# Query heads transposed in pairs, last head tiles at lower steps, attention-output transposes between two groups of matmuls

### Which function is being tuned?

```
x = x + 0.5 * swiglu_1(rmsnorm(x))               # D 1024, D_FF 2816
h = rmsnorm(x)
q_lat, kv_lat, k_rope, xc, gB, gC, gates = split(h @ w_in)
q = rope(rmsnorm_per_head(rmsnorm(q_lat) @ w_uq))     # 8 heads of 64 + 32 (rotary)
k = rope(rmsnorm_per_head([rmsnorm(kv_lat) @ w_uk, k_rope]))
v = rmsnorm(kv_lat) @ w_uv
y_a = causal_softmax(q k^T / sqrt(96)) v @ w_proj_attn
y_b = (gB * conv3(gC * xc)) @ w_proj_conv
x = x + (sigmoid(gA) * y_a + sigmoid(gb) * y_b) @ w_out
x = x + 0.5 * swiglu_2(rmsnorm(x))               # x: 16 x 2048 x 1024, float32
```

### What does the change do?

The q heads are kept in two blocks, the 64 plain columns of all heads and then the 32 rotary columns of all heads. Six transposes of 128 columns (two plain parts of 64 or four rotary parts of 32 each) replace eight of 96; the results go to QT by one ScalarE operation and five of VectorE, where one of VectorE did it. The head tiles 2 and 3 are put at other steps. In merge chunk 0 the conv product goes before `attn_tr`, and the first gate product of chunk 1 between it and the attention product, for which piece m41 is taken while m40 is held. At the start, the second part of the parameters is loaded once FFN chunk 3 is there, and the small operations on it go to step 7.

```
-    qf = atok_f[:, 512:1280].rearrange("p (h d) -> p h d", h=NH)
+    qf = atok_f[:, 512:1280]
+    qfn = qf[:, 0:512].rearrange("p (h d) -> p h d", h=NH)
+    qfr = qf[:, 512:768].rearrange("p (h d) -> p h d", h=NH)
...
-           reads=[d_x[xb][c], d_rbc, d_par], writes=d_dst)
+           reads=[d_x[xb][c], d_rbc, d_parg], writes=d_dst)
...
-            for h in range(NH):
-                op("pe", lambda e, h=h: e.transpose(out=tqv[0:96, h, :], in_=qf[:, h, :], identity=identb[:]),
-                   reads=[d_qf, d_id], writes=[d_tq], signal=(h == NH - 1))
-            op("dve", lambda e: e.tensor_scalar(out=QT[0:96, :, tsl], in0=tqv[0:96, :, :],
-                                                 scalar1=par[0:96, P_GQC:P_GQC + 1], scalar2=None, op0=ALU.mult),
+            for a in range(6):
+                op("pe", lambda e, a=a: e.transpose(out=tqv[:, a, :], in_=qf[:, a * 128:(a + 1) * 128], identity=identb[:]),
+                   reads=[d_qf, d_id], writes=[d_tq], signal=(a == 5))
+            qd = QT[:, :, tsl].rearrange("p (a b) s -> p a b s", b=2)
+            qr = QT[:, :, tsl].rearrange("p (a b) s -> p a b s", b=4)
+            op("act", lambda e: e.activation(out=qd[0:64, :, 0, :], in_=tqv[0:64, 0:4, :], func=AF.Copy,
+                                              scale=par[0:64, P_GQC:P_GQC + 1]),
                reads=[d_tq, d_par, d_gqc], writes=[d_QT[tt]])
+            op("dve", lambda e: e.tensor_scalar(out=qd[0:64, :, 1, :], in0=tqv[64:128, 0:4, :],
+                                                 scalar1=par[64:128, P_GQC:P_GQC + 1], scalar2=None, op0=ALU.mult),
+               reads=[d_tq, d_par, d_gqc], writes=[d_QTo[tt]])
+            for i in range(4):
+                op("dve", lambda e, i=i: e.tensor_copy(out=qr[64:96, :, i, :], in_=tqv[i * 32:(i + 1) * 32, 4:6, :]),
+                   reads=[d_tq], writes=[d_QTo[tt]])
...
-            s0 = 9 + 5 * tt
-            for i, f in ((0, t_mm), (0.5, t_red), (1, t_stat), (1.5, t_q), (2, t_k), (2, t_trk), (3, t_kr), (4.5, t_tr)):
+            s0 = (9, 14, 19, 23)[tt]
+            e0 = 4.5 if tt < 2 else 3.5
+            for i, f in ((0, t_mm), (0.5, t_red), (1, t_stat), (1.5, t_q), (2, t_k), (2, t_trk), (2.5, t_kr), (e0, t_tr)):
...
-            w = m4["w"] if c == 0 else w_get(f"m4{c}")
+            w = m4["w"] if c == 0 else m4["w1"] if c == 1 else w_get(f"m4{c}")
...
-            pga, dpga = m4[12] if c == 0 else psum(MB)
+            pga, dpga = m4[12] if c == 0 else m4["g1"] if c == 1 else psum(MB)
...
-            if c > 0:
+            if c > 1:
                 for _ in gate_mm(w, 12, (pga, dpga)):
                     pass
...
-            if c == 0:
-                attn_tr()
...
+            if c == 0:
+                attn_tr()
+                m4["w1"] = w_get("m41", keep=("m40",))
+                m4["g1"] = psum(MB)
+                for _ in gate_mm(m4["w1"], 12, m4["g1"]):
+                    pass
             pya, dpya = psum(MB)
...
-    fw.dma("sp", s_set, [lambda e: e.dma_start(out=par[:, P_GQH:NPAR], in_=par_d[:, P_GQH:NPAR]),
-                         lambda e: e.dma_start(out=pos_t[:], in_=pos_d[:, :])], writes=[d_par[0], d_pos])
...
+    def load_params():
+        fw.wait("sp", [d_act[3]])
+        fw.dma("sp", s_set, [lambda e: e.dma_start(out=par[:, P_GQH:NPAR], in_=par_d[:, P_GQH:NPAR]),
+                             lambda e: e.dma_start(out=pos_t[:], in_=pos_d[:, :])], writes=[d_par[0], d_pos])
...
+            sched[4] = [load_params] + sched.get(4, [])
+            for n, t in ((7, late_params), (8, angles), (9, L(reduce_angle, 0.0)), (11, L(sine, sinT, d_sin)),
```

More of the change, by code:

```diff
@@ L317, in pack_params @@
     par[:, P_GKC] = 1.0
-    par[0:64, P_GQC] = np.asarray(inp["q_head_norm"], f32)[0:64]
-    par[0:64, P_GKC] = np.asarray(inp["k_head_norm"], f32)[0:64]
+    for i in (0, 64):
+        par[i:i + 64, P_GQC] = np.asarray(inp["q_head_norm"], f32)[0:64]
+        par[i:i + 64, P_GKC] = np.asarray(inp["k_head_norm"], f32)[0:64]
     return par
@@ L377, in build_program @@
     d_QT = [Dep(f"QT{t}") for t in range(TPG)]
+    d_QTo = [Dep(f"QTo{t}") for t in range(TPG)]
     attn_tok = sb("attn_tok", [128, TPG, 512], BF16)
@@ L480, in build_program @@
     tA, tB, tC, tI = [QT_f[:, i * 1024:(i + 1) * 1024].bitcast(F32) for i in range(4)]
-    d_tA, d_tB, d_tC, d_tI = [[Dep(f"tt{i}")] + d_QT for i in range(4)]
+    d_tA, d_tB, d_tC, d_tI = [[Dep(f"tt{i}")] + d_QT + d_QTo for i in range(4)]
     tA = tA.rearrange("p (t f) -> p t f", f=16)
@@ L858, in t_q @@
             sinb = sinT[:, gt_, None, :].broadcast_to([128, NH, 16])
-            rope(qf[:, :, 64:80], qf[:, :, 80:96], qr_t[:, :, 0:16], qr_t[:, :, 16:32], cosb, sinb,
+            rope(qfr[:, :, 0:16], qfr[:, :, 16:32], qr_t[:, :, 0:16], qr_t[:, :, 16:32], cosb, sinb,
                  [t.rearrange("p (h d) -> p h d", h=NH) for t in rt], d_rt, [d_qr, d_cos, d_sin], [d_qf])
@@ L865, in t_k @@
                 pv_ = pq[:, 0:384].rearrange("p (h d) -> p h d", h=4)
-                op("dve", lambda e, pv_=pv_, o=o: e.tensor_tensor(out=qf[:, o:o + 4, 0:64], in0=pv_[:, :, 0:64],
+                op("dve", lambda e, pv_=pv_, o=o: e.tensor_tensor(out=qfn[:, o:o + 4, :], in0=pv_[:, :, 0:64],
                                                                   in1=rhl[:, o:o + 4, None].broadcast_to([128, 4, 64]),
@@ L1027, in emit_S @@
                                         start=True, stop=True),
-               reads=[d_KT[kt], d_KTo[kt], d_KTr[kt]] + d_QT[jmin:], writes=[dps])
+               reads=[d_KT[kt], d_KTo[kt], d_KTr[kt]] + d_QT[jmin:] + d_QTo[jmin:], writes=[dps])
             pb = si % 4
@@ L1133, in mixer @@
             op("dve", lambda e, b=b, c=c: e.tensor_tensor(out=mrgT[:, c, :], in0=m1[b][:], in1=m2[b][:], op=ALU.add),
-               reads=[d_m1[b], d_m2[b]], writes=[d_mrg[c]] + (d_QT if c == 0 else []))
+               reads=[d_m1[b], d_m2[b]], writes=[d_mrg[c]] + (d_QT + d_QTo if c == 0 else []))
             for t in side_m4.get(c, ()):
@@ L1140, in wo_mm @@
                 op("pe", lambda e, k=k: e.matmul(po[:], lhsT=wv[:, k, :], rhs=mrgT[:, k, :], start=(k == 0), stop=(k == 7)),
-                   reads=[dw, d_mrg[k]] + (d_QT if c == 7 and k == 7 else []), writes=[dpo], signal=(k == 7))
+                   reads=[dw, d_mrg[k]] + (d_QT + d_QTo if c == 7 and k == 7 else []), writes=[dpo], signal=(k == 7))
         def wo_ev(c, po, dpo):
@@ L1202, in build_program @@
             norm_add(c - 1)
[L1203 to L1208, removed]
     TWO_PI = 2.0 * math.pi
@@ L1211, in build_program, with late_params @@
     C2 = TWO_PI - C1
+    def load_params():
+        fw.wait("sp", [d_act[3]])
+        fw.dma("sp", s_set, [lambda e: e.dma_start(out=par[:, P_GQH:NPAR], in_=par_d[:, P_GQH:NPAR]),
+                             lambda e: e.dma_start(out=pos_t[:], in_=pos_d[:, :])], writes=[d_par[0], d_pos])
+    def late_params():
+        op("dve", lambda e: e.tensor_copy(out=identb[:], in_=par[:, P_ID:P_ID + 128]), reads=[d_par], writes=[d_id])
+        op("dve", lambda e: e.tensor_copy(out=trib[:], in_=par[:, P_TRI:P_TRI + 128]), reads=[d_par], writes=[d_tri])
+        op("dve", lambda e: e.memset(negM[:], -SM_SHIFT), writes=[d_negM])
+        op("dve", lambda e: e.tensor_tensor(out=par[:, P_GQC:P_GQC + 1], in0=par[:, P_GQC:P_GQC + 1], in1=par[:, P_GKC:P_GKC + 1],
+                                             op=ALU.mult), reads=[d_par], writes=[d_gqc])
+        op("dve", lambda e: e.tensor_copy(out=posf[:], in_=pos_t[:]), reads=[d_pos], writes=[d_posf])
     def angles():
@@ L1306, in build_program @@
                 sched = nsched
-            for n, t in ((8, angles), (9, L(reduce_angle, 0.0)), (11, L(sine, sinT, d_sin)),
+            sched[4] = [load_params] + sched.get(4, [])
+            for n, t in ((7, late_params), (8, angles), (9, L(reduce_angle, 0.0)), (11, L(sine, sinT, d_sin)),
                          (12, L(reduce_angle, 0.5 * math.pi)), (14, L(sine, cosT, d_cos)), (26, load_uqkv)):
```

### What did one profiled run look like?

One profiled execution on the slowest core, in us unless ns is written; L12 is line 12 of the kernel. 1 busy time (PEld: TensorE's weight loads), 2 busy tenths in 40 slices (PEclk: granted clock), 3 DMA queues, 4 the chain that ended last, 5 costly groups with the idle time before them and its releaser, 6 DMA issues.

```text
span 3072.0 us, 49838 instructions; the slowest of 8 cores (3068.7 to 3072.0 us)
## 1 busy us (share of the span) xinstructions
PE 3042.8 (99%) x16807; PEld 1442.3 (47%) x16807; DVE 1412.9 (46%) x2781; ACT 1278.6 (42%) x1983; POOL 384.1 (13%) x725
## 2 busy tenths in 40 slices
PE   8999999999999999999999999999999999999999
PEld 3444444444445444454444444444444544445544
DVE  4355554552545525455244552545425454254441
ACT  2244353631447314493143431446225562255730
POOL 1110110011100111001110011101111001110010
PEclk9999999999999999999999999999999999999999
DMA  9997898798986989859897998888988969878597
GB/s 175 162 151 128 145 148 156 140 167 139 151 166 123 156 141 146 158 96 161 146 158 140 161 164 144 136 169 141 166 141 132 180 113 166 144 130 155 86 156 147
DMA packets 122935, 451.87 MB, mean 147 GB/s; under 512 B 13888, under 2 KB 15040, under 8 KB 122560
## 3 DMA queue, kind: packets, MB, share of 16 engines
q0 software_dynamic: 103824, 414.82, 82.7%
q1 hardware_dynamic: 18864, 33.85, 3.7%
HBM read 846.62 MB, written 16.78 MB: 281 GB/s over the span
## 4 chain that ended last, share of the span: by engine, by line
PE 97%; DMA 2%; ACT 0%; DVE 0%; issue 0%; SPq 0%; DVEq 0%; ACTq 0%; POOLq 0%
PE bank L651 39%; PE bank L724 20%; PE bank L972 10%; PE bank L951 7%; PE bank L1026 4%; PE bank L1140 4%; PE bank L1121 4%; PE bank L752 2%; PE bank L1068 2%; PE bank L1126 2%; DMA ring<-ws 1%; PE bank L817 1%; PE bank L902 0%; PE bank L812 0%; PE bank L821 0%; PE bank L615 0%
## 5 line engine op out<-in xcount | busy, mean ns | idle before, releaser
L651 PE MATMUL bank<-hT,ring 128*128 128x512 bf16 x4768 | 1051.0, 380 | 9.8 <-DMA ring<-ws 7.5
L651 PEld LDWEIGHTS bank<-hT,ring 128*128 128x128 bf16 x4768 | 464.1, 98 | 567.5 <-issue 18.6
L533 POOL DMA_DIRECT2D ring<-ws x720 | 383.3, 535 | 2661.6 <-PE bank L651 959.6
L724 PE MATMUL bank<-actT,ring 128*128 128x512 bf16 x2816 | 615.6, 379 | 0.2 <-DMA ring<-ws 0.2
L1030 ACT ACTIVATE actT<-bank,negM,par_sb 128x512 bf16<-128x512 f32 (+3 forms) x640 | 424.4, 724 | 155.4 <-PE bank L1026 113.9
L658 DVE TENSOR_TENSOR actT<-sg,bank 128x512 bf16<-128x512 f32 x340 | 233.5, 687 | 550.7 <-PE bank L651 435.0
L657 ACT ACTIVATE sg<-bank 128x512 f32<-128x512 f32 x340 | 203.1, 597 | 587.9 <-PE bank L651 528.7
L724 PEld LDWEIGHTS bank<-actT,ring 128*128 128x128 bf16 x2816 | 274.0, 98 | 325.2 <-issue 0.7
L972 PE MATMUL bank<-hT,ring 128*128 128x512 bf16 x1344 | 379.5, 380 | 2.8 <-DMA ring<-ws 2.8
L727 DVE SCALAR_TENSOR_TENSOR xres<-bank,xres 128x512 f32<-128x512 f32 x128 | 88.5, 692 | 324.4 <-PE bank L724 324.4
L1026 PE MATMUL bank<-QT,KT 96*128 96x512 bf16 (+3 forms) x640 | 220.8, 349 | 0.0
(11 more groups left out here) (150 smaller groups left out, 2414.5 us busy)
## 6 DMA issues: line engine op xcount, KB each, us to landing
ring<-ws POOLq DMA_DIRECT2D x352, 512.0 KB, 8.8
ring<-ws POOLq DMA_DIRECT2D x128, 704.0 KB, 8.7
ring<-ws POOLq DMA_DIRECT2D x64, 896.0 KB, 10.6
ring<-ws POOLq DMA_DIRECT2D x64, 768.0 KB, 11.6
ring<-ws POOLq DMA_DIRECT2D x104, 256.0 KB, 9.8
xres<-x SPq DMA_DIRECT2D x64, 256.0 KB, 17.4
out<-xres SPq DMA_DIRECT2D x64, 256.0 KB, 10.0
uqkv<-ws POOLq DMA_DIRECT2D x1, 1088.0 KB, 19.0
```

The costliest lines, as they stand in the source:

```text
L533: [lambda e, off=off, wo_=wo_, F=F: e.dma_start(out=ring[:, off:off + F], in_=ws_d[:, wo_:wo_ + F])],
L651: op("pe", lambda e, k=k, a_=a_, wv=wv, pb=pb: e.matmul(pb[:], lhsT=wv[:, a_, k, :], rhs=h_[:, k, :], start=(k == 0), stop=(k == 7)), read ...
L724: op("pe", lambda e, kc=kc, wv=wv, ab=ab: e.matmul(ab[:], lhsT=wv[:, kc, :], rhs=actT[:, kc, :], start=(kc == 0), stop=(kc == NFC - 1)), r ...
```

### How long did it take before?

| | |
|---|---|
| time, three runs | median 3341.37 us, 3073.15 to 3454.24 |
| the profiled execution | 3073.66 us, span 3072.0 us |
| span of the eight cores | 3068.7 to 3072.0 us, granted clock 0.998 to 0.999 |
| TensorE busy | 3042.8 us, 99% |
| VectorE, ScalarE busy | 1412.9 us, 1278.6 us |
| GpSimd busy | 384.1 us |
| weight queue | 82.7% of 16 DMA engines |
| chain that ended last | PE 97%, DMA 2% |

### What did the forecast say?

TensorE was taken to bound the kernel everywhere, busy 3042.8 of 3072.0 us. The sum was 3073.5 - 9 (gap) - 3.5 (transposes) - 1 (start) = 3060 us, 8 times in 10 between 3050 and 3073.

### Did it help?

Run time stayed within half a per cent, down by 0.25%.

Over all twelve timed runs each, the median went from 3074.11 to 3065.26 us. The ratio to the kernel before, from the undisturbed runs, is 0.9975, with a 95% interval of 0.9965 to 0.9985: 7.7 us less (4.6 to 10.8), where the forecast sum was 13.5 us less. Executions in which the chip lowered one die's clock, such as the one behind the median of 3341.37 us ahead of the change, are left out of every comparison here.

What follows compares the result with a forecast made beforehand.

Steps and rivals of the forecast that it cites:

- forecast sum: Whole kernel: 3073.5 us less 9, 3.5 and 1 us, giving 3060 us.
- The gap: Before the attention output's transposes: TensorE's 9.1 us of waits in eight groups get covered by independent matmuls; 9 us less.
- Fewer q transposes: Q tiles: two fewer transposes for each of 32 tiles, about 0.055 us apiece; 3.5 us less.
- nothing on the path: Q evictions and last tile: extra operations cost no time, as no TensorE wait on QT is shown; no size added.
- The last tile two steps earlier: Last q tile of a group: coming two steps earlier, it keeps the added evictions off the path; no size added.
- The start: Kernel start, where TensorE waits 8.8 us for weights: moving the parameter load out from among them gives 1 us less.
- a microsecond of such waits: First group's second merge piece, read about 2 us sooner: may cost a microsecond; later groups have longer attention stages to hide it.
- The strongest way to be slower: Merge pieces, first freed later and second read earlier: each of eight groups stalls some 4 us; 32 us more, 3092 us.

### Why was the prediction right about the size of the gap and wrong about two small terms?

The main cause of the measured gain is the new order in merge chunk 0. Before, TensorE waited 9.1 us in all, in eight groups, ahead of the transposes of the attention output, for VectorE's last head or for a bank that ScalarE read. With the new order put alone into the kernel before, these waits were gone and the mean of the cores fell by 9.0 us (ratio 0.9976, 0.9965 to 0.9987); the whole change has 0.9975.

The forecast was 3060 us, between 3050 and 3073, for a change of 13.5 us; measured were 3065.26 us and 7.7 us by the ratio. Point by point:

**The gap, 9 us less: right.** The prediction read two kinds of wait ahead of the output transposes, at most 1.4 us each, and put eight matmuls, 1.7 us of work, on either side of the transposes. Both sides are needed. With the conv product moved ahead and no gate product behind the transposes, the kernel became slower (ratio 1.0012, mean core 3.4 us more), since the attention product then waited 13.1 us for ScalarE's evictions. The last eviction ends 2.56 us after the first transpose starts; the transposes fill 0.9 us of that, and the gate product, 1.8 us in that place, the rest.

**Fewer q transposes, 3.5 us less: the rate was right and half of it was lost.** Six transposes take TensorE 0.11 us less than eight, as forecast; there are four tiles in each of the eight groups, 32 in all. The failed step was that the six new evictions were called "nothing on the path", from the fact that no wait on QT itself was shown. They hold the PSUM bank, not only QT. One ScalarE and five VectorE operations, one after the other, read the bank for 3.4 us after the transposes began, where one VectorE operation was done after 1.5 us. The product of the next tile that makes its values (the V product) writes that bank; it started 0.15 us after the last of them, 0.11 us late. The first two tiles of each group lost all that they had saved. With their transposes half an FFN chunk earlier the delay was gone and the gate/up chunks were 1.8 us shorter in all. So by the positions in the trace the term was 1.8 us, not 3.5.

ScalarE's one operation reads partitions 0 to 63 of the bank and VectorE's first one 64 to 127. The trace shows VectorE starting at 822.08, after ScalarE's end at 821.97, because the program makes a second engine that reads a bank wait for the first. The Trainium skill ("PSUM — Partial Sum Buffer", "PSUM bank collisions raise a hardware error") says that two engines may access one bank at the same time as long as they are in different quadrants of 32 partitions. By it, the order of these two reads is stricter than it has to be; no run here shows the two in parallel.

**The last tile two steps earlier, nothing on the path: right, and the new steps are needed for it.** With the transposes in pairs alone, at the old steps, the scores started 0.49 us later in three of eight groups, because the four rotary copies kept VectorE from the FFN's last result; with the whole change they start as before. The prediction gave the earlier step as a reason and did not say what it avoids: what stands behind the moved operations in VectorE's queue.

**The start, 1 us less: wrong in sign.** With this part alone the mean core took 2.2 us more. With the parameter load put back and the rest of the part kept it was level with before (ratio 1.0000, 0.9990 to 1.0011). The prediction took the load from a stretch where TensorE waits for data and expected these waits to shrink. In the first 30 us they were 5.4 us a core with the load moved and 5.4 us with it put back; from 30 to 100 us they were 3.0 and 0.65 us. So nothing was gained at the old place and 2.3 us lost at the new one, a stretch in which the DMA engines are busy all their time (share 1.02 to 1.03 from 30 to 100 us). That the load's place is the cost is shown; why is not. That it adds to the time of the weights in a full stretch is argued from these shares, but at its old place the DMA engines had little time left as well (share 0.87 from 8 to 16 us in the kernel before and 0.98 with the load put back, on core 0). The load also stands right ahead of the next group's loads of x in SyncE's queue now, and no run separates the two.

In that stretch 180 GB/s were moved. Over the whole span a core read 846.62 MB from HBM for 451.87 MB moved, since the weights are float32 there and bf16 in SBUF; by this ratio the stretch reads about 337 GB/s, an estimate. The Trainium skill ("HBM Reference", "Specifications (TRN2)") gives some 358 GB/s as what a core effectively gets; the estimate is 6% below that.

**The spread of the cores, not in the sum.** The time is that of the slowest core. Before, the slowest stood 2.4 us above the mean of the eight; with the new merge order alone 3.9 us, and with the change 3.7 us. So 9.0 us of the mean were 7.5 us of the slowest. The waits for weights in the merge chunks, 3.5 us on one core and none on four others, are a part of it; the rest is open. The prediction named a microsecond of such waits in the first group and left it out of its sum: in the first group there were none, and the 0.85 us a core came from the fourth group on.

**The strongest way to be slower, 4 us of stalls in each group from holding a weight piece longer: did not come.** The release in program order moves by a chunk, but GpSimd waits only for the last reader: the load into the place of the first piece went out at 334.02 us, and at 333.72 us before.

Worked out again: 9.0 less for the gap, 1.8 less for the transposes, 2.2 more for the start and 1.3 more for the spread make 7.3 us less, beside 7.7 (4.6 to 10.8) measured. The sum closes less well in the mean of the cores: 8.6 us less by the terms, 7.9 to 8.1 measured, by which of the two groups of runs of the kernel before is taken. The start and the spread together were 4.5 us off the forecast sum and the transposes 1.7 us; the forecast held because its range was wide beside them and the one large term was right. One thing stays open: the paired transposes alone, at their old steps, took 1.3 us more in the mean. In the trace they save 1.9 us around the FFNs and lose 2.9 us between the conv projections and the output projection, and only 1.5 us of that loss, the late scores, has a shown cause.

### What carries over to other kernels?

An operation whose input is late and whose result is soon read needs independent work on both sides: ask what it waits for, and how long after it its own result is ready. When one eviction is split into several, follow the bank to its next writer and the queue of the evicting engine to its next operation; a wait on the output tensor is not the only one. And a load moved away from a wait may gain nothing there and cost at its new place: look at the waits in both.

### What was not expected of the hardware?

Four VectorE copies of 32x256 bf16 from PSUM took 1.46 us, three times the 0.49 us of one 64x512 operation on the same bank, for twice its elements per partition in all (1024 and 512). Transposes of 96 and of 128 columns both cost about 0.055 us apiece in a row (0.61 us for eight, 0.50 us for six, 0.39 us for four), so a transpose of fuller tiles is simply cheaper per column. Two loads of 253 and 16 KB (the parameters and the positions), moved into the full stretch, cost 2.2 us of 3068 in the mean of the cores; at that stretch's 180 GB/s their bytes are 1.5 us, an estimate.
